# Rotated queries of the next head pair, computed among the score tiles of the pair before

## The chip, the cores and the metric

The kernel runs on one core of one Trainium2 chip. The time is in microseconds (us) of device time for one execution of the whole program. Three runs of the kernel before took 3044.96, 3050.83 and 3052.55 us; the median is 3050.83 us. A difference under 0.3% (about 9 us) can hardly be told from none with runs of this kind.

## The reference

The program is one inference step of a two-layer decoder over a prompt of 1024 tokens and eight sample tokens: an mLSTM layer, then a layer of multi-head latent attention, each followed by a gated MLP. The change touches only the attention of the prompt in the second layer:

```python
# cq = rms_norm(h @ w_dq, g_q): 384 features, all 16 heads share it and the latent ckv
q = (cq @ w_uq).reshape(bsz, s, 16, 64 + 32)
q_nope, q_pe = q[..., :64], apply_rope(q[..., 64:], pos)
k_nope = einsum('bkc,chd->bkhd', ckv, w_uk);  v = einsum('bkc,chd->bkhd', ckv, w_uv)
sc = einsum('bqhd,bkhd->bhqk', q_nope, k_nope) + einsum('bqhr,bkr->bhqk', q_pe, kpe)
p = softmax(where(k_pos <= q_pos, sc * ATT_SCALE, -inf))
o = einsum('bhqk,bkhd->bqhd', p, v)       # then x = x + gate * (o @ w_o)
```

## The kernel before, in words

Every weight and activation is held as two parts, a "head" and a "rest", and a product is three matmuls (head by head, rest by head, head by rest). GpSimd (POOL) splits the weights into their two parts.

The attention works through eight pairs of heads. Pair `p` holds head `2p` (e = 0) and head `2p + 1` (e = 1). Its steps on TensorE (PE) are written out in `pe_attention`, in this order:

- **The seam between pairs.** Three projections of 1024 tokens: `rope` (the 32 + 32 rotary features of both heads and their swapped copy, part 1 of the weights, three K tiles), `queries` (part 0, three K tiles) and `keys` (part 2, two K tiles). Between the second and third stand 36 small matmuls of eight columns for the sample tokens. Inside the first projection, behind its first K tile, stands `sums(2p - 1)`, the column sums of the probabilities of the previous pair's second head; it waits until POOL has added all of that head's probability tiles (`p_added`).
- **The merged steps.** Eight `max` tiles give the row maxima of head 2p. In even pairs they alternate with `values`, in odd pairs from 3 on with `out` (the output projection of earlier heads).
- **The score phase of head 2p, then that of head 2p + 1.** Score tile `j` (128 keys by up to 1024 queries, shorter by 128 with each j) is followed one tile later by its `product` with the values. In the phase of the first head the maxima of the second stand between them. In the phase of the second head only `sums(2p)` stands there, behind the second score tile.

All tiles but the products and sample queries go through a ring of three PSUM slots of 1024 columns. `ATT_STEPS` and `RING` list the steps in order; step F takes slot F mod 3 and waits until step F - 3 has been emptied (`ring_take`).

The other engines follow the same order:

- **VectorE (DVE)**: `row_inverse` (L1943, a reciprocal that empties `sums`), `rope` (L1965 and L1967 multiply the projection in PSUM by cosine and sine, L1975 adds the two results for each head, SBUF operands only), `rests` (L1980 and L1988, the rests of queries and keys, which empty their slots), `rope_samples` (L1997 to L2003), `normalize` (L1952), then the maxima (L2011) and the residual additions of `out` (L2023).
- **ScalarE (ACT)**: the heads of the queries (L1904), of the rotated queries (L1908) and of the keys (L1911), in the order q0, q1, rotated 0, k0, rotated 1, k1; then the exponentials of the score tiles (L1898).
- **POOL**: the rests of the rotated queries (L1573), the weight splits (L1523, L1525), and the addition of each probability tile to that of tile 0 (L1567). The weights of pair p + 1 are split between the additions of head 2p and those of head 2p + 1.

The exponentials of a head write tile 0 to a buffer of its own and the later tiles alternately to two buffers. So exponential `j` waits until POOL has added tile j - 2 (and PE has multiplied it).

Of the kernel before, what the change touches and what calls it, by code (L numbers as in the profile page):

```python
# [85 lines left out]
PAIRS, SPLIT_UNITS = MH // 2, []  # L86
# [22 lines left out]
def score_fills(p, e):  # L109

    h = 2 * p + e
    fills = [("scores", h, 0)]
    for j in range(NCK):
        if j < NCK - 1:
            fills.append(("scores", h, j + 1))
        if e == 0 and j < len(MAXES):
            at = sum(MAXES[:j])
            fills += [("max", h + 1, NCK - 1 - k) for k in range(at, at + MAXES[j])]
        if e == 1 and j == 0:
            fills.append(("sums", h - 1))  # L120
        fills.append(("product", h, j))
        if e == 0 and j == len(MAXES):
            fills.append(("turn", h + 1))
    return fills


def pair_steps(p):

    start = [("sums", 2 * p - 1)] if p else []
    return start + [("rope", p), ("queries", p), ("samples", p), ("keys", p)] + merged_fills(p) \  # L130
        + score_fills(p, 0) + [("convert", p - 1)] * (p > 0) + score_fills(p, 1)


# [41 lines left out]
def program(nc, t, ctx):  # L175
# [1311 lines left out]
    def filled(eng, step):  # L1487

        eng.wait_ge(ring_full, AT[step] + 1)
# [5 lines left out]
    def later(h, j):  # L1495

        return 7 * h + j - 1
# [32 lines left out]
    def pool_attention(L, N):  # L1530
        pool = nc.gpsimd
        fl(pool, T_DQ + 2)
        pool_split(("heads", 0), None)
        pool.wait_ge(lat_split, 2)
        pool.wait_ge(out_done, 16 * 6)
        cos = L["cos"]
        split_done(pool, ("heads", 0))

        def one(tile, r):
            n = r.stop - r.start  # L1540
            v = ones[r, :].unsqueeze(1).to_broadcast([n, NCK, P])
            pool.tensor_tensor(tile[r, :].rearrange("p (t q) -> p t q", q=P), v, v, ALU.mult).then_inc(rows_set, 1)

        def zero(tile, r):
            pool.tensor_tensor(tile[r, :], cos[r, 0:SEQ], cos[r, 0:SEQ], ALU.subtract).then_inc(rows_set, 1)

        one(N["kh"][0], AUG[0])
        for k, (tile, r) in enumerate(((N["ql"][0], AUG[0]), (N["kl"][0], AUG[0]), (N["qh"][1], slice(32, 64)),
                                       (N["kh"][1], slice(32, 64)))):
            pool.wait_ge(rows_set, k + 1)  # L1550
            zero(tile, r)
        pool.wait_ge(rows_set, 5)
        one(N["kh"][1], AUG[1])
        pool.wait_ge(rows_set, 6)
        zero(N["ql"][1], slice(32, 64))
        pool.wait_ge(rows_set, 7)
        zero(N["kl"][1], slice(32, 64))
        pool.wait_ge(rows_set, 8)

        def add(h):  # L1560
            p0 = N["p0"][h % 2]
            pool.wait_ge(pv_done, 8 * h + 1)
            for j in range(1, NCK):
                emptied(pool, ("scores", h, j))
                if j > 1:
                    pool.wait_ge(p_added, later(h, j))
                pool.tensor_tensor(p0[:, j * P:SEQ], p0[:, j * P:SEQ], probabilities(N, h, j), ALU.add)\  # L1567
                    .then_inc(p_added, 1)

        def rotated_rest(p):  # L1570
            for e in range(2):
                pool.wait_ge(rot_head, 2 * p + e + 1)
                pool.tensor_tensor(N["ql"][e][ROT[e], :], N["rot"][ROT[e], 0:SEQ], N["qh"][e][ROT[e], :].bitcast(F32),  # L1573
                                   ALU.subtract).then_inc(rot_rest, 1)
                pool.wait_ge(rot_rest, 2 * p + e + 1)
            if p:
                filled(pool, ("rope", p))
                pool.tensor_tensor(N["qh"][1][AUG[1], :], ident_row(AUG[1]), ident_row(AUG[1]), ALU.subtract)\
                    .then_inc(rows_reset, 1)
                pool.wait_ge(rows_reset, p)  # L1580

        for p in range(PAIRS):
            i = p // 2
            if p % 2 == 0:
                pool.wait_ge(smp_full, p + 1)
                for which in range(2):
                    pool_split(("values", i, which), None)
                split_done(pool, ("values", i, 1))
            rotated_rest(p)
            if p % 2 == 0:  # L1590
                add(2 * p)
                pool_split(("heads", p + 1), ("values", i, 3))
                add(2 * p + 1)
                pool.wait_ge(p_added, 7 * (2 * p + 2))
            else:
                pool_split(("out", i, 0), ("out", i - 1, KT - 1) if i else None)
                add(2 * p)
                if p < PAIRS - 1:
                    pool_split(("heads", p + 1), ("keys", p))
                add(2 * p + 1)  # L1600
                pool_split(("out", i, 1), ("out", i - 1, KT - 1) if i else None)
                split_done(pool, ("out", i, 1))
# [110 lines left out]
    def pe_attention(L, N):  # L1713
# [17 lines left out]
        def projection(step, part, p):  # L1731
            split_done(pe, ("heads", p))
            xh, xl = (ckh, ckl) if part == 2 else (cqh, cql)
            n = 2 if part == 2 else 3
            ring_take(step)
            for kt in range(n):
                if step[0] == "rope" and kt == 1 and p:
                    sums(2 * p - 1)
                mm = products(lambda c: ring_slot(step, 512, 512 * c), hi[0][:, 3 * part + kt, :],
                              lo[0][:, 3 * part + kt, :], xh[:, kt, :], xl[:, kt, :], HALVES, kt == 0, kt == n - 1)  # L1740
            mm.then_inc(ring_full, 1)
# [101 lines left out]
            mm.then_inc(ring_full, 1)  # L1843

        for p in range(PAIRS):
            projection(("rope", p), 1, p)
            projection(("queries", p), 0, p)
            samples(p)
            projection(("keys", p), 2, p)
            for step in merged_fills(p) + score_fills(p, 0) + score_fills(p, 1):  # L1850
                if step[0] == "max":
                    maxima(*step[1:])
                elif step[0] == "values":
                    values(*step[1:])
                elif step[0] == "out":
                    out(*step[1:])
                elif step[0] == "turn":
                    turn(*step[1:])
                elif step[0] == "scores":
                    scores(*step[1:])  # L1860
                elif step[0] == "product":
                    product(*step[1:])
                else:
                    sums(*step[1:])
        sums(MH - 1)
# [62 lines left out]
    def dve_attention(S, L, N):  # L1928
# [77 lines left out]
        def evict(step):  # L2006
            F = AT.get(step)
            if step[0] == "max":
                _, h, qt = step
                filled(dve, step)  # L2010
                dve.tensor_reduce(N["nm"][:, h % 2, qt:qt + 1], ring_slot(step, (qt + 1) * P), AX.X, ALU.max,  # L2011
                                  negate=True).then_inc(ring_free[F % 3], 1)
            elif step[0] == "turn":
                e = step[1] % 2
                filled(dve, step)
                dve.tensor_tensor(qh[e][AUG[e], :].rearrange("p (t q) -> p t q", q=P),
                                  ring_slot(step, P)[0:NCK].unsqueeze(1).to_broadcast([NCK, NCK, P]),
                                  ident[0:NCK, 0:NCK].unsqueeze(2).to_broadcast([NCK, NCK, P]),
                                  ALU.mult).then_inc(ring_free[F % 3], 1)
            elif step[0] == "out":  # L2020
                m = step[2]
                filled(dve, step)
                dve.scalar_tensor_tensor(x[:, m, 0:SEQ], ring_slot(step), mod[:, MODL + GT1 + m, 0:1],  # L2023
                                         x[:, m, 0:SEQ], ALU.mult, ALU.add).then_inc(ring_free[F % 3], 1)
            elif step[0] == "sums":
                row_inverse(step[1])
                normalize(step[1])
            elif step[0] == "convert":
                p = step[1]
                dve.wait_ge(at_head, p + 1)  # L2030
                dve.tensor_tensor(N["atl"][:, p % 2, :], N["att"], N["ath"][:, p % 2, :].bitcast(F32),
                                  ALU.subtract).then_inc(at_rest, 1)

        for p in range(PAIRS):
            if p:
                row_inverse(2 * p - 1)
            rope(p)
            rests(p)
            rope_samples(p)
            if p:  # L2040
# [598 lines left out]
```

## Time and profile before

| what | value |
|---|---|
| median of three runs | 3050.83 us |
| the profiled execution's own time | 3048.48 us |
| its span, first to last instruction | 3046.4 us |
| PE busy | 2810.0 us, 92% of the span |
| DVE busy | 1459.7 us, 48% |
| POOL busy | 1517.6 us, 50% |
| ACT busy | 608.3 us, 20% |
| mean granted TensorE clock | 0.959 |

A busy share is an average over the whole program. The eight pairs take about 540 us of it, from 1590 to 2130 us. In the rows below a time in the first column is counted from the start of the span; the second number is how long the row's instructions took together; what stands in brackets is how long the engine sat idle before them and what ended that.

### The profile page before, as it was taken

The numbers are of one execution on the slowest core, as the hardware profiler recorded it, in microseconds if no ns is written. First come the engines' busy times: TensorE is split into PE (matmuls) and PEld (weight loads), VectorE is DVE, ScalarE is ACT, GpSimd is POOL, SyncE is SP. The second block draws the span as 40 slices with busy tenths as digits, with TensorE's granted clock in tenths as the row PEclk, the third lists the DMA queues.
The fourth block names the chain that finished last, engine by engine and source line by source line (L and its number), as shares of the span: only waits on it lengthen the run. The fifth ranks groups of instructions, "written<-read, shape, count | busy, mean of one in ns | idle before, by whom it ended". The sixth has DMA issues, their size and how long they took to land.

```text
span 3046.4 us, 42732 instructions
## 1 busy us (share of the span) xinstructions
PE 2810.0 (92%) x16960; PEld 2539.9 (83%) x16960; DVE 1459.7 (48%) x2015; ACT 608.3 (20%) x773; POOL 1517.6 (50%) x1593
## 2 busy tenths in 40 slices
PE   5999999989999999998868999998779999999996
PEld 3888889879999999997855666666559999999996
DVE  3442423364444544444665564655345454454444
ACT  4312030340000000002442322222231001000002
POOL 3433332375555555556445645454125666566554
PEclk9999999999999999999878999999879999999998
DMA  5342424232222222221000000002331111111111
GB/s 211 112 120 98 106 82 120 57 107 90 69 75 70 69 76 83 76 69 45 30 32 14 25 9 23 9 23 59 103 85 42 48 48 48 48 41 48 48 41 65
DMA packets 93753, 199.90 MB, mean 66 GB/s; under 512 B 25210, under 2 KB 52218, under 8 KB 92830
## 3 DMA queue, kind: packets, MB, share of 16 engines
q1 hardware_dynamic: 91026, 196.27, 20.4%
q10 hardware_dynamic: 2640, 2.44, 0.3%
q8 instruction: 58, 0.95, 0.1%
q14 instruction: 29, 0.24, 0.0%
HBM read 188.07 MB, written 10.61 MB: 65 GB/s over the span
## 4 chain that ended last, share of the span: by engine, by line
PE 85%; DVE 6%; ACT 3%; SPq 2%; issue 1%; DMA 1%; POOL 1%; DVEq 0%; POOLq 0%; ACTq 0%
PE ps L635 68%; PE ps L1809 4%; PE ps L1830 3%; PE ps L594 1%; PE ps L1782 1%; PE ps L1761 1%; PE ps L616 1%; SPq L2059 1%; SPq L2058 1%; PE ps L1727 1%; SPq L2061 1%; PE ps L1212 1%; PE ps L1222 1%; PE ps L1203 0%; DMA ada_raw_start<-in_ada_units 0%
## 5 line engine op out<-in xcount | busy, mean ns | idle before, releaser
L555 POOL TENSOR_TENSOR w_hi<-w_raw,ones 128x256 fp32r<-128x256 f32 x684 | 520.2, 793 | 1054.2 <-PE ps L635 944.5
L560 POOL TENSOR_TENSOR w_lo<-w_raw,w_hi 128x256 fp32r<-128x256 f32 x684 | 622.3, 941 | 13.4
L635 PE MATMUL ps<-hn_head_f,w_hi 128*128 128x344 f32 x2112 | 451.1, 322 | 16.1 <-DVE hn_rest_f L800 16.1
L635 PE MATMUL ps<-hn_rest_f,w_hi 128*128 128x344 f32 x2112 | 448.7, 321 | 0.0
L635 PE MATMUL ps<-hn_head_f,w_lo 128*128 128x344 f32 x2112 | 447.5, 320 | 0.0
L635 PEld LDWEIGHTS ps<-hn_head_f,w_hi 128*128 128x128 f32 x2112 | 355.5, 189 | 27.4 <-issue 27.1
L635 PEld LDWEIGHTS ps<-hn_rest_f,w_hi 128*128 128x128 f32 x2112 | 357.1, 189 | 0.0
L635 PEld LDWEIGHTS ps<-hn_head_f,w_lo 128*128 128x128 f32 x2112 | 353.8, 188 | 0.0
L690 DVE SCALAR_TENSOR_TENSOR x<-ps,mod,x 128x688 f32<-128x688 f32 x208 | 194.2, 934 | 311.3 <-PE ps L635 311.3
L635 PE MATMUL ps<-h_head,w_hi 128*128 128x344 f32 x1056 | 225.5, 322 | 7.5 <-DVE h_rest L929 7.5
L635 PE MATMUL ps<-h_head,w_lo 128*128 128x344 f32 x1056 | 225.6, 322 | 0.0
L635 PE MATMUL ps<-h_rest,w_hi 128*128 128x344 f32 x1056 | 223.6, 320 | 0.0
L908 DVE TENSOR_SCALAR norm_buf_f<-a_ext,conv_w_now 128x1024 f32<-128x1024 f32 x44 | 43.5, 988 | 354.0 <-ACT a_ext L979 345.8
L1567 POOL TENSOR_TENSOR p_first<-p_first,p_later 128x896 f32<-128x896 f32 (+6 forms) x112 | 143.2, 1279 | 114.0 <-PE ps L1830 75.1
L635 PEld LDWEIGHTS ps<-h_head,w_hi 128*128 128x128 f32 x1056 | 178.2, 189 | 16.5 <-issue 8.4
L635 PEld LDWEIGHTS ps<-h_rest,w_hi 128*128 128x128 f32 x1056 | 178.6, 190 | 0.0
L635 PEld LDWEIGHTS ps<-h_head,w_lo 128*128 128x128 f32 x1056 | 177.7, 189 | 0.0
L986 ACT ACTIVATE h_head<-h_tmp 128x1032 fp32r<-128x1032 f32 x44 | 46.9, 1067 | 589.5 <-PE ps L635 504.6
L635 PE MATMUL ps<-hn_head_m,w_hi 128*128 128x344 f32 x600 | 139.6, 342 | 13.8 <-DVE hn_rest_m L800 8.6
L2011 DVE TENSOR_REDUCE neg_max<-ps 128x1 f32<-128x1024 f32 (+7 forms) x128 | 92.2, 752 | 87.6 <-PE ps L1784 87.1
L635 PE MATMUL ps<-hn_rest_m,w_hi 128*128 128x344 f32 x600 | 130.1, 326 | 0.0
L635 PE MATMUL ps<-hn_head_m,w_lo 128*128 128x344 f32 x600 | 130.1, 326 | 0.0
(416 smaller groups left out, 4455.6 us busy)
## 6 DMA issues: line engine op xcount, KB each, us to landing
w_raw<-in_w_units SPq DMA_DIRECT2D x187, 512.0 KB, 3.5
ada_raw<-in_ada_units SPq DMA_DIRECT2D x96, 512.0 KB, 4.3
ada_raw_start<-in_ada_units SPq DMA_DIRECT2D x16, 512.0 KB, 14.6
x<-in_x SPq DMA_DIRECT2D x8, 516.0 KB, 6.4
row_bcast<-row_scratch SPq DMA_DIRECT2D x4, 1032.0 KB, 6.0
out_y<-y_tiles SPq DMA_DIRECT2D x8, 516.0 KB, 3.0
state_s<-in_state_C SPq DMA_DIRECT2D x4, 1024.0 KB, 7.9
out_C_sample<-state_s SPq DMA_DIRECT2D x4, 1024.0 KB, 10.0
```

The source lines that it names most:

```text
L555: ins = pool.tensor_tensor(hi[s][:, k:k + 2, :], raw[u % 2][:, k:k + 2, :], ones[:, :].unsqueeze(1).to_broadcast([P, 2, P]), ALU.mult)
L560: ins = pool.tensor_tensor(lo[s][:, k:k + 2, :], raw[u % 2][:, k:k + 2, :], hi[s][:, k:k + 2, :].bitcast(F32), ALU.subtract)
L594: mm = nc.tensor.matmul(ps[q:q + 32, bank, :], sc[:, kt * NC9:kt * NC9 + 32], w[:, 4 * k:4 * k + 4, :].rearrange("p q c -> p (q c)"), star ...
L616: mm = pe.matmul(ps[:, bank, k * NC9:(k + 1) * NC9], ada_rows[g >= G_FF - 1][:, bank - 6, k * P:(k + 1) * P], sel[:, :], start=True, stop= ...
L635: mm = nc.tensor.matmul(out(c), w, v[:, a:b], start=(first and p_ == 0), stop=(last and p_ == 2))
L690: dve.scalar_tensor_tensor(x[:, m, 0:2 * CH].rearrange("p (c n) -> p c n", n=CH), v[:, 0:2, :], g, x[:, m, 0:2 * CH].rearrange("p (c n) -> ...
L908: S_dve.done(dve.tensor_scalar(cv[:, 0:SEQ], a[:, 2:2 + SEQ], w(2), w(3), ALU.mult, ALU.add))
L986: act.activation(F["hh"][:, f, :], F["htmp"][:, f, :], ACT.Copy).then_inc(hh_ready, 1)
L1567: pool.tensor_tensor(p0[:, j * P:SEQ], p0[:, j * P:SEQ], probabilities(N, h, j), ALU.add)\
L1809: pe.matmul(ring_slot(step, n, c), a[e][r, tk], b[e][r, q0 + c:q0 + c + n], start=(p_ == 0), stop=(p_ == 2 and c > 0))
L1830: mm = pe.matmul(ps[HALF[half], 6 + e, (t0 // 2) * P:512], N["v"][:, j, c:c + 64], tiles[:, t0 - j::2, :], start=(j == 0), stop=(j == NCK ...
L2011: dve.tensor_reduce(N["nm"][:, h % 2, qt:qt + 1], ring_slot(step, (qt + 1) * P), AX.X, ALU.max, negate=True).then_inc(ring_free[F % 3], 1)
```

## The change

The rope projection of pair p + 1 and its rotation on DVE move out of the seam. They now stand in the score phase of pair p's second head, behind its second score tile and the product of the second tile (`j == 1`). Pair 0 keeps its rope at the start; seven pairs are affected. In the seam, `sums(2p - 1)` is now issued inside `queries`, which is first there. POOL waits for `queries` instead of `rope` before it resets rows of the second query tile.

```diff
         fills.append(("product", h, j))
         if e == 0 and j == len(MAXES):
             fills.append(("turn", h + 1))
+        if e == 1 and j == 1 and p < PAIRS - 1:
+            fills.append(("rope", p + 1))
     return fills
 ...
     start = [("sums", 2 * p - 1)] if p else []
-    return start + [("rope", p), ("queries", p), ("samples", p), ("keys", p)] + merged_fills(p) \
+    if p == 0:
+        start = [("rope", 0)]
+    return start + [("queries", p), ("samples", p), ("keys", p)] + merged_fills(p) \
 ...
             if p:
-                filled(pool, ("rope", p))
+                filled(pool, ("queries", p))
 ...
-                if step[0] == "rope" and kt == 1 and p:
+                if step[0] == "queries" and kt == 1 and p:
                     sums(2 * p - 1)
 ...
         for p in range(PAIRS):
-            projection(("rope", p), 1, p)
+            if p == 0:
+                projection(("rope", 0), 1, 0)
             projection(("queries", p), 0, p)
 ...
+                elif step[0] == "rope":
+                    projection(step, 1, step[1])
 ...
+            elif step[0] == "rope":
+                rope(step[1])
 ...
             if p:
                 row_inverse(2 * p - 1)
-            rope(p)
+            else:
+                rope(0)
             rests(p)
```

On DVE, before, from the middle of a pair into the next seam (`att_rest` is the rest of the attention output, `row_inv` the reciprocal of `sums`, `sin` and `ada_raw_56` the two products of the rotation, `k_rot` the rotated queries, `ada_raw_57` the normalised output):

```order
L2031 TENSOR_TENSOR att_rest<-ada_raw_57,att_head 128x1024
L1943 RECIPROCAL row_inv<-ps 128x512
L1952 TENSOR_TENSOR ada_raw_57<-ps,row_inv 64x4x128 x2
L1943 RECIPROCAL row_inv<-ps 128x512
L1965 SCALAR_TENSOR_TENSOR sin<-ps,cos 64x1024
L1967 SCALAR_TENSOR_TENSOR ada_raw_56<-ps,sin 64x1024
L1975 TENSOR_TENSOR k_rot<-sin,ada_raw_56 32x1024 x2
L1980 SCALAR_TENSOR_TENSOR q_rest_184<-ps,q_head_182 64x1024
```

The same stretch of DVE after the change (its lines are numbered a few higher):

```order
L2040 TENSOR_TENSOR att_rest<-ada_raw_57,att_head 128x1024
L1950 RECIPROCAL row_inv<-ps 128x512
L1959 TENSOR_TENSOR ada_raw_57<-ps,row_inv 64x4x128 x2
L1972 SCALAR_TENSOR_TENSOR sin<-ps,cos 64x1024
L1974 SCALAR_TENSOR_TENSOR ada_raw_56<-ps,sin 64x1024
L1982 TENSOR_TENSOR k_rot<-sin,ada_raw_56 32x1024 x2
L1950 RECIPROCAL row_inv<-ps 128x512
L1987 SCALAR_TENSOR_TENSOR q_rest_184<-ps,q_head_182 64x1024
```

The four rotation instructions have moved ahead of the second reciprocal, that of the seam; the rests of the queries now follow that reciprocal at once.

On PE, before, at the seam: the last products of the second head, then the rope projection with `sums` (`p_first_192,ones`) behind its first K tile, then `queries`:

```order
L1830 MATMUL ps<-p_later_194,v_tokens 64x128
L635 MATMUL ps<-cq_head,w_hi_52 128x512 x2
L635 MATMUL ps<-cq_rest,w_hi_52 128x512 x2
L635 MATMUL ps<-cq_head,w_lo_54 128x512 x2
L1727 MATMUL ps<-p_first_192,ones 64x512 x2
L635 MATMUL ps<-cq_head,w_hi_52 128x512 x2
L635 MATMUL ps<-cq_rest,w_hi_52 128x512 x2
L635 MATMUL ps<-cq_head,w_lo_54 128x512 x2
```

On PE after the change, in the score phase: the product of the second tile (j = 1), the nine pairs of matmuls of the rope projection, and then the fourth score tile (j = 3; before, it stood right behind that product):

```order
L1834 MATMUL ps<-p_later_194,v_tokens 64x512
L639 MATMUL ps<-cq_head,w_hi_52 128x512 x2
L639 MATMUL ps<-cq_rest,w_hi_52 128x512 x2
L639 MATMUL ps<-cq_head,w_lo_54 128x512 x2
L639 MATMUL ps<-cq_head,w_hi_52 128x512 x2
L639 MATMUL ps<-cq_rest,w_hi_52 128x512 x2
L639 MATMUL ps<-cq_head,w_lo_54 128x512 x2
L639 MATMUL ps<-cq_head,w_hi_52 128x512 x2
L639 MATMUL ps<-cq_rest,w_hi_52 128x512 x2
L639 MATMUL ps<-cq_head,w_lo_54 128x512 x2
L1813 MATMUL ps<-q_head_183,k_head_187 128x512
```

Eighteen matmuls of 512 columns per pair change places. The seam keeps the same form with one projection less; ACT and POOL keep their order of instructions.

## Rows read from the trace of the kernel before

**Rows 1.** Eight pairs, window view: busy us of PE, PEld, DVE, ACT, POOL; granted clock

```profile
1590.00:2130.00 540.00, 493.41 (x2467) 349.10 (x2465) 302.13 (x297) 143.80 (x205) 271.68 (x174) 0.95 0.08 23
```

**Rows 2.** Longest wait of PE there: waiting line, releaser, total us, times, longest

```profile
PE ps L1782 <- DVE x L2023: 9.5, 6, 2.3
```

**Rows 3.** PE in order of time, seam ahead of pair 3

```profile
1755.31 0.73 PE L635 MATMUL ps<-cq_head,w_hi 128*128 128x512 f32 x2
...
1756.91 1.08 PE L1727 MATMUL ps<-p_first,ones 128*64 128x512 f32 x4
1757.92 0.74 PE L635 MATMUL ps<-cq_head,w_hi 128*128 128x512 f32 x2
1758.50 0.63 PE L635 MATMUL ps<-cq_rest,w_hi 128*128 128x512 f32 x2
...
1760.82 0.62 PE L635 MATMUL ps<-cq_head,w_hi 128*128 128x512 f32 x2
...
1769.32 0.63 PE L635 MATMUL ps<-ck_head,w_lo 128*128 128x512 f32 x2
...
1774.45 0.73 PE L635 MATMUL ps<-att_head,w_hi 128*128 128x512 f32 x2 [1.19 <-DVE k_rest L1988]
```

**Rows 4.** DVE in the same seam

```profile
1761.43 1.22 DVE L1965 SCALAR_TENSOR_TENSOR sin<-ps,cos 64x1024 f32<-64x1024 f32 x1
...
1771.04 1.22 DVE L1988 TENSOR_TENSOR k_rest<-ps,k_head 64x1024 fp32r<-64x1024 f32 x1 [2.14 <-ACT k_head L1911]
1773.17 1.23 DVE L1988 TENSOR_TENSOR k_rest<-ps,k_head 64x1024 fp32r<-64x1024 f32 x1 [0.91 <-ACT k_head L1911]
```

**Rows 5.** ACT in the same seam

```profile
1769.99 1.02 ACT L1911 ACTIVATE k_head<-ps 64x1024 fp32r<-64x1024 f32 x1 [1.66 <-PE ps L635]
```

**Rows 6.** PE, score phase of head 5 (pair 2): score tiles 3 and 5

```profile
1747.54 0.56 PE L1809 MATMUL ps<-q_head,k_head 128*128 128x512 f32 x2
...
1751.36 0.44 PE L1809 MATMUL ps<-q_head,k_head 128*128 128x384 f32 x1
```

**Rows 7.** Weight loads of PE there: the product of tile 7

```profile
1754.95 0.19 PEld L1830 LDWEIGHTS ps<-p_later,v_tokens 128*64 128x64 f32 x2 [0.24 <-ACT p_later L1898]
```

**Rows 8.** ACT there: exponentials of tiles 3, 4, 6 and 7

```profile
1748.93 0.70 ACT L1898 ACTIVATE p_later<-ps 128x640 f32<-128x640 f32 x1 [1.48 <-PE ps L1811]
1750.67 0.60 ACT L1898 ACTIVATE p_later<-ps 128x512 f32<-128x512 f32 x1 [1.04 <-PE ps L1811]
...
1753.45 0.38 ACT L1898 ACTIVATE p_later<-ps 128x256 f32<-128x256 f32 x1 [0.70 <-PE ps L1811]
1754.62 0.28 ACT L1898 ACTIVATE p_later<-ps 128x128 f32<-128x128 f32 x1 [0.79 <-PE ps L1811]
```

**Rows 9.** POOL there, grouped by line and shape: additions of tiles 3, 4, 5

```profile
L1567 POOL TENSOR_TENSOR p_first<-p_first,p_later 128x640 f32<-128x640 f32 x1 | 1.6, 1562 | 0.2 <-ACT p_later L1898 0.2
L1567 POOL TENSOR_TENSOR p_first<-p_first,p_later 128x512 f32<-128x512 f32 x1 | 1.3, 1278 | 0.1
L1567 POOL TENSOR_TENSOR p_first<-p_first,p_later 128x384 f32<-128x384 f32 x1 | 1.0, 1003 | 0.1
```

**Rows 10.** POOL in order of time: a weight split ahead of these additions, a rest

```profile
1741.76 3.23 POOL L1525 TENSOR_TENSOR w_lo<-w_raw,w_hi 128x1024 fp32r<-128x1024 f32 x1
...
1772.24 2.35 POOL L1573 TENSOR_TENSOR q_rest<-k_rot,q_head 32x1024 fp32r<-32x1024 f32 x1 [1.39 <-ACT q_head L1908]
```

**Rows 11.** The rotation's additions on DVE: shortest, median, longest ns; first, last start

```profile
L1975 DVE TENSOR_TENSOR k_rot<-sin,ada_raw x16: 1211/1217/2799, 1568.6 to 2056.9; 32x1024 f32<-32x1024 f32 x16
```

**Rows 12.** POOL in order of time beside the first pair's rotation

```profile
1567.80 1.88 POOL L1545 TENSOR_TENSOR k_head<-cos 32x1024 fp32r<-32x1024 f32 x1
1569.76 2.75 POOL L1542 TENSOR_TENSOR k_head<-ones 8x1024 fp32r<-8x1024 f32 x1
```

**Rows 13.** Seams ahead of pairs 2 and 4, window view as in rows 1

```profile
1690.00:1728.00 38.00, 32.57 (x170) 26.08 (x171) 22.26 (x24) 11.42 (x15) 16.08 (x11) 0.91 0.10 32
1834.00:1872.00 38.00, 33.56 (x164) 27.32 (x165) 22.29 (x24) 10.87 (x14) 15.34 (x11) 0.87 0.10 32
```

## Prediction

> **What bounds the kernel now.** I read the window of the eight pairs first. PE is busy for 493.41 of 540 us there and idle for 46.6 [rows 1]; the other engines are busy for at most 302.13. So a move can gain only by filling PE's idle time, and can lose by adding to it. PE's waits say where the idle time lies: the largest sum is 9.5 us, for the residual additions of `out` on DVE [rows 2], and it belongs to the seams. Next I followed one seam in order of time on three engines. PE starts at 1755.31, has the rope and `sums` done by 1760.82, and issues the last pair of the keys at 1769.32 without a wait; the first wait ends at 1774.45, 1.19 us long, for `k_rest`, which frees the keys' slot [rows 3]. DVE starts on that rest at 1771.04 after an idle 2.14 us, and on its second half after an idle 0.91 us, both times for ACT's key heads [rows 4]. ACT had itself been idle for 1.66 us until PE finished the keys [rows 5]. So PE waits, in the end, for a chain that starts when its own key projection ends: keys, ACT, `k_rest`, and what DVE does after that. The rotation (L1965 from 1761.43 [rows 4]) is long done when that chain starts. It is hidden now.
>
> **What leaves the seam.** Of PE's work, one projection of nine pairs of matmuls. Five pairs take from 1758.50 to 1760.82, 0.464 us each, and the first pair behind another kind of matmul takes 0.58 [rows 3]. `queries` takes the place of `rope` around `sums`, so nine plain pairs go: 9 x 0.464 = 4.2 us. Of DVE's, four steps of about 1.22 us [rows 4, 11], 4.9 us, of which nothing was on the path. What follows in the seam is the same chain behind the keys, 4.2 us nearer to the seam's start. The ring is no obstacle: behind the keys the next tile needs the slot of `sums`, then that of `queries`, then that of the keys, and of the three the keys' slot comes free last, as before. POOL's reset now waits for `queries`, which stands where `rope` stood and is filled well before the rotated rests that precede the reset on POOL. So the waits of PE in the seam stay what they are, and I count no gain there. What bounds this from the other side is PE's whole idle time, the 46.6 us of rows 1; the idle 2.14 us ahead of `k_rest` speaks for the zero.
>
> **What the score phase gets.** The same projection, entered once more from another kind of matmul: 0.58 + 8 x 0.464 = 4.3 us. The difference of 0.1 us per pair is all that the move itself costs PE: 7 x 0.1 = 0.8 us with the decimals kept. Its weights are in time: POOL's split for the next pair ends at 1741.76 + 3.23 = 1744.99 [rows 10], 2.5 us before the place at 1747.54 where the projection now starts [rows 6]. Were that cover gone, PE would wait there for the difference. The slot that rope takes in the ring is needed again by score tile 5: that tile comes at 1751.36 + 4.3 = 1755.7 [rows 6]. Rope is on PE from 1747.54 to about 1752.0 (the last pair is 0.63 long, as the keys' is [rows 3]), and DVE, free then, empties it with two steps of 1.22 us by 1754.5. That leaves 1.2 us.
>
> **The collision.** What costs is DVE's last two steps, the additions of L1975. They are due at 1754.5, and POOL is adding probability tiles then; in the seam POOL was idle. How these two engines get on is shown by the first pair, whose rotation lies beside POOL's work. Of 16 such additions the median is 1.217 us and the longest 2.799 [rows 11]; and of POOL's two operations there, the one of 1.88 us and the next of 2.75 [rows 12], the second is 0.87 longer. Read together: a DVE addition waits until POOL's running operation ends, and POOL's next one is held up by 0.87 us. Steps that read PSUM do not do that: `k_rest` at 1773.17 takes 1.23 us and POOL's rest beside it 2.35 [rows 4, 10], so the first two steps of the rotation cost POOL nothing. The Trainium skill, "SBUF — State Buffer", section "SBUF: two separate sides", says the same as a rule: a DVE operation with two SBUF inputs and a GpSimd operation lock the shared port for a whole instruction, and the other blocks. By that rule alone the collision below takes place; without it the sum would end at the 0.8 us above.
>
> Now in order of time, head 5, everything from score tile 3 on 4.3 us later than before. Exponential 3 ends at 1748.93 + 0.70 + 4.3 = 1753.9 [rows 8]; POOL adds tile 3 from 1754.0 to 1755.6 (1.562 [rows 9]). DVE's first addition waits until then and ends about 1756.7. The addition of tile 4 (exponential 4 ends at 1750.67 + 0.60 + 4.3 = 1755.6 [rows 8]) takes 1.278 + 0.87 and ends at 1757.8. DVE's second addition waits again. The addition of tile 5 takes 1.003 + 0.87 and ends at 1759.8 [rows 9]. Exponential 6 needs tile 4 added and was due at 1753.45 + 4.3 = 1757.75: nothing lost. Exponential 7 needs tile 5 added and was due at 1754.62 + 4.3 = 1758.9 [rows 8]: it starts at 1759.8, 0.9 us late. PE already waits for this exponential today (0.24 us at the weights of the product of tile 7 [rows 7]), so the 0.9 us goes into PE's path whole. `sums` in the seam stands 1.6 us behind the seam's start (1756.91 - 1755.31 [rows 3]) and stays covered.
>
> The bounds of this term: nothing, if DVE's steps fall into gaps of POOL (0 us); and 2.1 us, if each addition holds POOL for its whole 1.22 instead of 0.87 and the second PSUM step too costs POOL the 0.5 us by which it overlaps the addition of tile 3. I take 0.9, by the row of the same instruction. Below nothing there is no reason for a gain, as PE is busy all through that phase but for the 0.24.
>
> **The sum.** 7 pairs x (0.1 + 0.9) = 0.8 + 6.3 = 7.1 us. The profiled execution took 3048.48 us (a span of 3046.4 and 2.1 around it), which gives 3055.6. That execution was 2.35 us below the median 3050.83, so the forecast is 0.16% above the median. A difference under 0.3%, 9.2 us, cannot be told from none here; I forecast no change that can be told, on the slow side.
>
> **Rivals.**
> 1. *No collision.* DVE's additions find POOL idle. Then only 0.8 us is left: 3049.3. For it: POOL has gaps of 0.2 us between additions [rows 9], and the projection gives it 4.3 us to catch up. Against: tile 3's addition starts 0.5 us before DVE's is due, and 1.56 us is long.
> 2. *The collision is dearer, and the kernel slower.* The place is the same, exponential 7 behind POOL's additions. At the upper bound of 2.1 us: 7 x 2.1 + 0.8 = 15.5, 3064.0. It decides from (9.2 - 0.8) / 7 = 1.2 us per pair on (counted from the profiled execution; from 1.5 on against the median). For it: POOL's weight split of 3.23 us [rows 10] ran beside another DVE step with SBUF operands, so such delays are common here. Against: 0.87 in the row of the very instruction.
> 3. *The rotation was on the path after all*, and the seam shortens with DVE's 4.9 us. The most it can give is 7 x 4.9 = 34 us, about what PE waits for in the seams: 3055.6 - 34 = 3021. From 14 us of it on, 2 us per pair, it would be told from none (3041.6 against the median). Against: DVE and ACT both stand idle before the chain that PE waits for [rows 4, 5].
> 4. *TensorE's clock.* The seams ahead of pairs 2 and 4 are the same work, yet the granted clock is 0.91 in one and 0.87 in the other [rows 13], a mix of stretches at 1.2 and at 2.4 GHz behind PE's waits. 0.04 of 38 us is 1.5 us per seam that comes and goes. If all seven were like these two (0.11 below full clock on the mean) and came out at full clock, 7 x 38 x 0.11 = 29 us would go: 3027. Nothing in the change removes the waits after which the clock falls, so I use this as scatter: some 1.5 us x the root of 7 = 4 us either way. The Trainium skill, "TensorE: Matmul & The Clock Gate", section "What's actually happening", says that the clock follows PE's recent activity on a grid of its own that no kernel sets; the two clocks for one work in this trace agree.
>
> **How the numbers follow.** The forecast 0.46, rival 1 0.20, rival 2 0.20, rivals 3 and 4 together 0.14. With a scatter of 4 us, the forecast, 4.8 us above the median, passes 9.2 us in one case of seven: slower 0.07, inside 0.39. Rival 1, 1.5 us below the median, stays inside in 0.19 and goes below in 0.01. Rival 2, 13.2 us above, is slower in 0.17 and inside in 0.03. Rivals 3 and 4 mostly come only in part: faster in 0.11, inside in 0.03. That makes faster 0.12, same 0.64, slower 0.24. The forecast's own range is 3048 to 3063. The range for 8 in 10 takes in rival 1 with its scatter and the upper bound of the collision: 3043 to 3066. About 0.11 is left out below and 0.06 above.
>
> **What would show it.** Right: L1975's successor on DVE at about 2 us instead of 1.2 for 14 of 16, POOL's additions of tiles 4 and 5 of odd heads longer by 0.9, and PE idle for about 1 us seven times at the last product of odd heads, released by ACT. The waits for `k_rest` and the residual additions in the seams unchanged, with the seam itself 4.2 us shorter. Wrong: if those waits shrink (rival 3), if L1975 stays at 1.2 (rival 1), or if score tile 5 or the moved projection itself waits on PE, for DVE or for POOL's split.

## The result and the profile after

The changed kernel takes 3056.00 us (median of 19 runs, 3049.26 to 3062.08). The kernel before takes 3049.08 in 19 runs of the same series (3043.97 to 3053.01). The ratio is 1.0024, with a 95% interval of 1.0017 to 1.0031: slower by 6.9 us, which is less than the 0.3% set as "no change". With 19 runs on each side the interval still excludes 1. The profiled execution has a span of 3057.3 us at a granted clock of 0.958 (0.959 before).

The spans also differ in stages that the change doesn't touch, so I compare the stretch that holds it: from the start of the first product to the start of the last `sums`, as the view of the tile `p_first` gives them. It is 2128.2 - 1594.0 = 534.2 us before and 2142.2 - 1601.5 = 540.7 after, 6.5 us more.

PE's waits in the eight pairs, after (waiting line, releaser: total us, times, longest):

```profile
PE ps L1786 <- DVE x L2030: 9.5, 6, 2.3
...
PE ps L1786 <- DVE neg_max L2018: 8.4, 5, 4.5
PE ps L1765 <- DVE k_rest L1995: 6.5, 3, 2.2
PE ps L1834 <- ACT p_later L1905: 6.4, 7, 0.9
```

The last line is new: seven waits of about 0.9 us at a product, for an exponential of ACT. The residual additions are what they were, 9.5 in 6 times [rows 2]. So 6.4 of the 6.5 us stand in one line. The next three views show what stands behind it: the rotation's additions on DVE (shortest, median and longest ns), then POOL's additions of the probabilities by shape (busy us, mean ns over 16 heads), after the change and before it.

```profile
L1982 DVE TENSOR_TENSOR k_rot<-sin,ada_raw x16: 1989/2155/2799, 1576.2 to 2061.2; 32x1024 f32<-32x1024 f32 x16
```

```profile
L1571 POOL TENSOR_TENSOR p_first<-p_first,p_later 128x512 f32<-128x512 f32 x16 | 26.1, 1630 | 8.4 <-ACT p_later L1905 7.2
L1571 POOL TENSOR_TENSOR p_first<-p_first,p_later 128x640 f32<-128x640 f32 x16 | 24.9, 1556 | 35.1 <-ACT p_later L1905 34.7
L1571 POOL TENSOR_TENSOR p_first<-p_first,p_later 128x384 f32<-128x384 f32 x16 | 21.5, 1345 | 6.3 <-ACT p_later L1905 5.2
```

```profile
L1567 POOL TENSOR_TENSOR p_first<-p_first,p_later 128x512 f32<-128x512 f32 x16 | 20.5, 1279 | 8.4 <-ACT p_later L1898 7.2
L1567 POOL TENSOR_TENSOR p_first<-p_first,p_later 128x384 f32<-128x384 f32 x16 | 16.0, 999 | 6.3 <-ACT p_later L1898 5.2
```

The median of DVE's additions went from 1.217 to 2.155 us [rows 11]. Two of the 16 are the first pair's, which did not move and take 2.13 and 2.80 us as before; the 14 that moved take 1.99 to 2.19. Of POOL's, 128x640 is as before, while 128x512 and 128x384 grew from 1.279 and 0.999 to 1.630 and 1.345 on the mean of 16 heads. Only 7 heads are affected, so each of those additions is (1.630 - 1.279) x 16 / 7 = 0.80 and (1.345 - 0.999) x 16 / 7 = 0.79 us longer.

One head in order of time (head 5; start, us, instruction, and in brackets the idle time before it and its releaser): DVE, POOL, ACT and PE.

```profile
1759.58 1.22 DVE L1972 SCALAR_TENSOR_TENSOR sin<-ps,cos 64x1024 f32<-64x1024 f32 x1 [2.75 <-PE ps L639]
...
1762.09 4.23 DVE L1982 TENSOR_TENSOR k_rot<-sin,ada_raw 32x1024 f32<-32x1024 f32 x2
...
1779.52 1.22 DVE L1995 TENSOR_TENSOR k_rest<-ps,k_head 64x1024 fp32r<-64x1024 f32 x1 [2.33 <-ACT k_head L1918]
```

```profile
1761.46 7.20 POOL L1571 TENSOR_TENSOR p_first<-p_first,p_later 128x640 f32<-128x640 f32 x5 [4.41 <-ACT p_later L1905]
```

```profile
1760.68 0.70 ACT L1905 ACTIVATE p_later<-ps 128x640 f32<-128x640 f32 x1 [5.68 <-PE ps L1815]
...
1765.36 0.38 ACT L1905 ACTIVATE p_later<-ps 128x256 f32<-128x256 f32 x1 [0.86 <-POOL p_first L1571]
1767.29 0.28 ACT L1905 ACTIVATE p_later<-ps 128x128 f32<-128x128 f32 x1 [1.55 <-POOL p_first L1571]
```

```profile
1767.62 0.43 PE L1834 MATMUL ps<-p_later,v_tokens 128*64 128x128 f32 x2 [0.91 <-ACT p_later L1905]
1767.99 0.72 PE L639 MATMUL ps<-cq_head,w_hi 128*128 128x512 f32 x2
...
1782.93 0.74 PE L639 MATMUL ps<-att_head,w_hi 128*128 128x512 f32 x2 [1.19 <-DVE k_rest L1995]
```

DVE's two additions take 4.23 us instead of 2.4, and POOL runs five additions without a gap. Exponential 3 stands 1760.68 - 1748.93 = 11.75 us later on the clock than before [rows 8]. Moved by that, exponential 6 is 0.16 us late and exponential 7 0.92 us, and PE waits 0.91 for the last one. The seam, from its first projection to the wait for `k_rest`, is 1782.93 - 1767.99 = 14.94 us instead of 1774.45 - 1755.31 = 19.14 [rows 3]: 4.20 shorter. The waits in it, 1.19 of PE and 2.33 of DVE, are about the same as before [rows 3, 4].

### The profile page after: what moved, and what is told of

Read it like the earlier page. It is cut to its first block, busy times and chain, and to the rows that moved or that the text cites. A ratio compares the mean times of both kernels' runs of the same rounds, so it can differ in the third digit from the quotient of the medians.

```text
span 3057.3 us, 42732 instructions
## 1 busy us (share of the span) xinstructions
PE 2816.6 (92%) x16960; PEld 2543.7 (83%) x16960; DVE 1471.5 (48%) x2015; ACT 608.3 (20%) x773; POOL 1528.7 (50%) x1593
## 4 chain that ended last, share of the span: by engine, by line
PE 85%; DVE 5%; ACT 3%; POOL 2%; SPq 2%; issue 2%; DMA 1%; POOLq 0%; DVEq 0%; ACTq 0%
PE ps L639 69%; PE ps L1813 4%; PE ps L1834 2%; PE ps L598 1%; POOL p_first L1571 1%; PE ps L1786 1%; PE ps L1765 1%; PE ps L620 1%; SPq L2068 1%; SPq L2071 1%; SPq L2069 1%; PE ps L1731 1%; PE ps L1226 1%; PE ps L1216 1%; PE ps L1207 0%
## 5 line engine op out<-in xcount | busy, mean ns | idle before, releaser
L1571 POOL TENSOR_TENSOR p_first<-p_first,p_later 128x896 f32<-128x896 f32 (+6 forms) x112 | 154.6, 1380 | 140.8 <-PE ps L1834 73.8
```

## The experiments

"Stretch" is the one defined above. "PE busy" is PE's busy time in the window view between the ends of that stretch; stretch less PE busy is PE's idle time. PE's work in the stretch is the same in all kernels, so this column shows what the granted clock did to it. Each ratio is against runs of the kernel before on the same chip; the other columns come from one profiled execution each.

| kernel | ratio [95%] | stretch, us | PE busy, us | PE waits for ACT at a product, us |
|---|---|---|---|---|
| before | 1 | 534.2 | 488.8 | none |
| after | 1.0024 [1.0017, 1.0031] | 540.7 | 489.0 | 6.4 |
| e11_adds_from_psum | 1.0000 [0.9991, 1.0009] | 534.3 | 489.2 | none |
| e1_adds_at_seam | 1.0012 [1.0003, 1.0021] | 538.0 | 490.6 | none |
| e3_rope_behind_product4 | 1.0021 [1.0012, 1.0030] | 540.5 | 491.8 | none |
| e2_adds_before | 1.0042 [1.0028, 1.0056] | 541.5 | 490.9 | 6.6 |
| e6_keys_first | 0.9956 [0.9942, 0.9970] | 520.8 | 487.3 | none |
| e7_before_keys_first | 0.9919 [0.9906, 0.9931] | 509.0 | 482.0 | none |
| e8_keys_first_at_product1 | 0.9944 [0.9931, 0.9958] | 517.1 | 482.4 | 6.4 |
| e9_adds_at_seam_samples_early | 0.9965 [0.9953, 0.9978] | 523.8 | 486.8 | none |
| e10_before_samples_early | 0.9935 [0.9921, 0.9949] | 514.0 | 481.1 | none |

**e1_adds_at_seam**: the projection and its two PSUM steps stay in the score phase; DVE's additions go back to the seam.

```diff
             S.sync()
+            if p == 0:
+                rotate(p)
+
+        def rotate(p):
             if p:
                 dve.wait_ge(rot_rest, 2 * p)
 ...
             if p:
                 row_inverse(2 * p - 1)
+                rotate(p)
```

> The changed kernel, but VectorE's two additions of the rotation (two SBUF operands each) go back to the seam, behind the reciprocal of the sums; the projection and the two multiplications, which read PSUM, stay in the score phase. Theory 1 (collision: each addition holds up GpSimd's next addition of probabilities by 0.87 us, so the exponential of tile 7 and PE's last product come 0.9 us late): the additions take 1.2 us again, GpSimd's additions of tiles 4 and 5 take 1.28 and 1.00, PE's wait for the last exponential (6.4 us in seven times) is gone, ratio to before 1.0003. Theory 2 (the pause itself: the projection holds back tile 3 by 4.3 us, and GpSimd, starved and then flooded, falls behind whatever VectorE does): the wait of 6 to 7 us stays, ratio 1.0024.

The waits for ACT at a product are gone, but the ratio is 1.0012, above the 1.0003 of the move alone, which its interval only just reaches. The stretch grew by 3.8 us: PE's idle time by 2.0, its busy time for the same work by 1.8. In the waits of this kernel and of the kernel before, the row maxima differ:

```profile
PE ps L1786 <- DVE neg_max L2022: 11.1, 4, 4.0
```

```profile
PE ps L1782 <- DVE neg_max L2011: 8.4, 4, 4.0
```

That is 2.7 us more. In the seam ahead of pair 2, DVE and POOL of e1_adds_at_seam, then the same of the kernel before:

```profile
1713.31 1.40 DVE L2014 TENSOR_TENSOR q_rot_samples<-rot_a_samples,rot_b_samples 32x8 f32<-32x8 f32 x2
```

```profile
1709.70 4.80 POOL L1577 TENSOR_TENSOR q_rest<-k_rot,q_head 32x1024 fp32r<-32x1024 f32 x2
```

```profile
1709.51 0.48 DVE L2003 TENSOR_TENSOR q_rot_samples<-rot_a_samples,rot_b_samples 32x8 f32<-32x8 f32 x2
```

```profile
1705.02 4.76 POOL L1573 TENSOR_TENSOR q_rest<-k_rot,q_head 32x1024 fp32r<-32x1024 f32 x2
```

Two additions of 32x8 elements, which stand between the keys' last rest and the row maxima, now wait for POOL's rotated rest: it ends at 1714.50, the first of them was due at 1713.31. Before, POOL's rest ended at 1709.78, 0.27 us after they were due. At the seams ahead of pairs 4 and 6 it is the same, 1.38 and 1.37 us instead of 0.50: together 2.7 us. By these rows the collision was not gone, it had moved. Why PE's busy time grew was not tried.

**e3_rope_behind_product4**: the whole rotation three tiles later, behind product 4 of the odd head.

```diff
-        if e == 1 and j == 1 and p < PAIRS - 1:
+        if e == 1 and j == 4 and p < PAIRS - 1:
```

> The changed kernel with the rope projection and rotation behind the product of tile 4 instead of tile 1. Theory 1: the two VectorE additions are due at the time when GpSimd ends the last tile, so at most tile 7's addition is stretched, which the sums in the seam cover by 1.6 us: PE's wait for the last exponential is gone, ratio to before 1.0003. Theory 2: the pause holds back tiles 5 to 7 in the same way, the wait stays at 4 to 7 us, ratio 1.0015 to 1.0024.

Again no wait for ACT at a product, and again not the ratio of the move alone: 1.0021. Ahead of pairs 2, 4 and 6 the rotation's two additions now meet POOL's weight splits and take 3.30 us each, which theory 1 had not foreseen. In the seam ahead of pair 2, DVE and POOL:

```profile
1695.63 6.63 DVE L1982 TENSOR_TENSOR k_rot<-sin,ada_raw 32x1024 f32<-32x1024 f32 x2
...
1711.08 2.09 DVE L2010 TENSOR_TENSOR q_rot_samples<-rot_a_samples,rot_b_samples 32x8 f32<-32x8 f32 x2
```

```profile
1695.48 2.38 POOL L1527 TENSOR_TENSOR w_hi<-w_raw,ones 128x1024 fp32r<-128x1024 f32 x1
1697.93 3.25 POOL L1529 TENSOR_TENSOR w_lo<-w_raw,w_hi 128x1024 fp32r<-128x1024 f32 x1
...
1711.08 1.89 POOL L1582 TENSOR_TENSOR q_head<-ones 8x1024 fp32r<-8x1024 f32 x1
```

DVE works without a gap between its two rows. So the samples' additions come after POOL's rests here and start together with its next step, the reset of 8x1024: 2.09 us instead of 0.48, and 1.94 instead of 0.50 at the seams ahead of pairs 4 and 6, together 4.5 us more. PE's waits for the row maxima grew by 3.4 us (11.8 against 8.4), and so did its idle time in all; its busy time for the same work grew by 2.9, at a granted clock of 0.94 against 0.95. Idle and busy time together are the 6.3 us by which the stretch grew. What each of the two collisions costs, and what lowered the clock, I did not separate.

**e2_adds_before**: the kernel before, with the same collision put in by hand; two additions of 32x1024 beside POOL's, whose values nobody reads.

```diff
+                if step[0] == "sums" and p < PAIRS - 1:
+                    filled(dve, ("scores", 2 * p + 1, 4))
+                    for e in range(2):
+                        r = slice(32 * e, 32 * e + 32)
+                        S.link(dve.tensor_tensor(tb[r, :], ta[r, :], tb[r, :], ALU.add))
```

> The kernel before, nothing moved, but with two additional VectorE additions (32x1024, two SBUF operands, result unused) in the score phase of seven odd heads, released by score tile 4, when GpSimd is adding tile 3. Theory 1: they take 2 to 2.8 us instead of 1.2, GpSimd's additions behind them are 0.87 us longer, PE waits about 0.9 us seven times for the exponential of tile 7, 6 us in all, ratio to before 1.0020. Theory 2: VectorE has idle time there, so nothing: no such wait, ratio 1.0000.

```profile
PE ps L1830 <- ACT p_later L1898: 6.6, 7, 1.1
```

The wait is there, without any move: the additions alone make it. They take 1.94 us on the mean of 14. The ratio, 1.0042 from 5 runs, is above what 6.6 us give (1.0022). The stretch in the profile grew by 7.3 us (1.0024), of which 5.2 are idle time of PE and 2.1 busy time for the same work. Why the runs are higher than the profile stays open.

**e11_adds_from_psum**: the change with everything in its place, except that each addition reads one operand from an idle PSUM bank. PE takes that bank for the next sample queries only once the additions are done.

```diff
                 pe.wait_ge(o_free, 2 * p - 1)
+                pe.wait_ge(rot_sum, 2 * p + 2)
 ...
-                dve.tensor_tensor(rot[ROT[e], 0:SEQ], ta[r, :], tb[r, :], ALU.add).then_inc(rot_sum, 1)
+                if p:
+                    dve.tensor_tensor(rot[ROT[e], 0:SEQ].rearrange("p (a b) -> p a b", a=2),
+                                      ps[r, 6, :].unsqueeze(1).to_broadcast([32, 2, 512]),
+                                      tb[r, :].rearrange("p (a b) -> p a b", a=2), ALU.add).then_inc(rot_sum, 1)
+                else:
+                    dve.tensor_tensor(rot[ROT[e], 0:SEQ], ta[r, :], tb[r, :], ALU.add).then_inc(rot_sum, 1)
```

> The change, but from the second pair on VectorE's two additions of the rotation take their first operand from an idle PSUM bank instead of SBUF. They keep place, size and type, so that only their use of SBUF differs; the rotated queries of 7 pairs are therefore other numbers than the reference's. Theory A (the price of the change is that a VectorE step with two SBUF operands and GpSimd's additions of the probabilities stop each other): the additions take about 1.2 us each instead of 2.0 to 2.8, GpSimd's 128x512 and 128x384 are back at 1.28 and 1.00 us, TensorE's 6.4 us of waits for ScalarE in the odd heads are gone, and the ratio is 1.0003, bounds 0.9996 to 1.0012. Theory B (the price is the extra 4.3 us of work in the score phase, which pushes the exponentials back, and the stretched additions only go along with it): the waits stay near 6.4 us and the ratio near 1.0024.

The additions on DVE, and POOL's by shape:

```profile
L1984 DVE TENSOR_TENSOR k_rot<-ps,ada_raw x14: 1215/1216/1217, 1620.2 to 2044.2; 32x1024 f32<-32x1024 f32 x14
```

```profile
L1571 POOL TENSOR_TENSOR p_first<-p_first,p_later 128x512 f32<-128x512 f32 x16 | 20.5, 1280 | 8.4 <-ACT p_later L1906 7.3
L1571 POOL TENSOR_TENSOR p_first<-p_first,p_later 128x384 f32<-128x384 f32 x16 | 16.0, 999 | 6.3 <-ACT p_later L1906 5.2
```

All of theory A: 1.216 us each with no scatter, POOL as before, no wait for ACT, a stretch of 534.3 us against 534.2, a ratio of 1.0000. The move by itself costs nothing that these runs can tell; the whole price of the change is that these steps take both operands from SBUF beside POOL's. The Trainium skill, "SBUF — State Buffer", section "SBUF: two separate sides", states that rule (both operands in SBUF: one engine blocks the other for an instruction); these rows agree, with 1.22 us here and 1.99 to 2.19 with both operands in SBUF. POOL's additions lost 0.80 us each to it, less than the 1.22 that DVE's addition takes alone.

**e6_keys_first**: e3 with the order of the seam turned round. The keys are projected first, then queries and samples; ACT and DVE follow, so that the keys' rests run beside the projection of the queries, and `sums` is issued inside `keys`. The cut shows the order of the steps; PE, ACT and DVE are rewritten to match.

```diff
-    return start + [("queries", p), ("samples", p), ("keys", p)] + merged_fills(p) \
+    return start + [("keys", p), ("queries", p), ("samples", p)] + merged_fills(p) \
 ...
```

> As the one before (rope behind the product of tile 4), and in the seam the keys are projected first, then queries and sample queries, with the heads on ScalarE and the rests on VectorE in that order. The reading of the trace is that PE's waits in the seam start at the end of the key projection: k head 0, rotated head 1, k head 1, k rest 1, 5 us in a row. With the rotation early and the keys first, two query heads and rests are all that follows the last projection. By that reading the wait for k_rest goes and the chain behind it is some 2 to 3 us shorter per seam: 14 to 20 us less, ratio to before 0.9935 to 0.9955. The rival is that the tail of VectorE (sample queries, normalisation, first maxima) sets the wait whatever comes ahead of it: then the waits for maxima and residual additions grow by what k_rest gives up, ratio 1.000.

It takes 3033.01 us, faster than both kernels; the interval of its ratio reaches the range expected. Of the waits for `k_rest`, some 12 us in the kernel before, 5.0 are left, and 5.0 us of waits for `q_rest` are new. Two runs take its parts apart.

**e7_before_keys_first**: that order in the kernel before, with the rotation left in the seam.

```diff
-    return start + [("rope", p), ("queries", p), ("samples", p), ("keys", p)] + merged_fills(p) \
+    return start + [("rope", p), ("keys", p), ("queries", p), ("samples", p)] + merged_fills(p) \
 ...
```

> The kernel before, with the rotation left in the seam, and only the order of the two other projections turned round: keys, then queries and samples, on TensorE, ScalarE and VectorE. Theory A (the gain of e6_keys_first, ratio 0.9956, is the order's alone, since the keys' rests then run under the projection of the queries): 0.9955, bounds 0.994 to 0.997, with the 9.5 us of waits for x down to about 5.5 as there. Theory B (the order pays only when rope has left the seam): 0.999 to 1.001.

**e8_keys_first_at_product1**: that order and the change, with the rotation where the change puts it.

```diff
-        if e == 1 and j == 4 and p < PAIRS - 1:
+        if e == 1 and j == 1 and p < PAIRS - 1:
```

> e6_keys_first, but with rope at the place of the change (behind the second score tile of the odd head) and no longer behind product 4. Theory A (the collision of VectorE's two additions with GpSimd's costs what it costs in the change, 0.9 us of TensorE's time at each of 7 odd heads): ratio 0.9956 + 6.3/3048 = 0.9977, bounds 0.9965 to 0.999, with a TensorE wait for ScalarE at the last product of about 6.4 us in 7 times. Theory B (the place makes no difference once the keys come first): 0.9956.

PE's waits for `k_rest` in the kernel before, then the waits of e7 and of e8:

```profile
PE ps L1761 <- DVE k_rest L1988: 6.5, 3, 2.2
...
PE ps L635 <- DVE k_rest L1988: 3.6, 3, 1.2
PE ps L1782 <- DVE k_rest L1988: 2.1, 1, 2.1
```

```profile
PE ps L1761 <- POOL w_lo L1525: 5.6, 3, 2.1
PE ps L1782 <- DVE x L2023: 5.6, 6, 1.0
PE ps L1782 <- DVE neg_max L2011: 4.2, 1, 4.2
```

```profile
PE ps L1834 <- ACT p_later L1905: 6.4, 7, 0.9
PE ps L1765 <- POOL w_lo L1529: 6.2, 3, 2.1
PE ps L1786 <- DVE x L2030: 5.6, 6, 1.0
PE ps L1786 <- DVE neg_max L2018: 4.5, 1, 4.5
```

e7 is the best kernel of the study, 3023.68 us, and beyond the bounds that I gave it. All three waits for `k_rest` are gone, those for the row maxima and the residual additions are 4.2 and 3.9 us shorter, and one for a weight split of POOL, 5.6, is new: PE's idle time in the stretch falls by 18.4 us, its busy time for the same work by 6.8. The lists of e7 and e8 differ mainly in the change's own line, 6.4 us in 7 times, and the two medians by 7.3 us, a factor of 1.0024: the price of the change is about the same in this order as in the old one. My theory A for e8 set that price on top of e6; it belongs on top of e7. The place behind product 4 (e6) has no wait for ACT at a product, but its stretch is 3.7 us longer than that of e8. PE's idle time in it is 1.2 us shorter and its busy time for the same work 4.9 us longer, at a granted clock of 0.95 against 0.96. Why stays open, and the intervals of the two ratios overlap.

**e10_before_samples_early** and **e9_adds_at_seam_samples_early**: the kernel before, and e1, with the samples' rotation ahead of the keys' rests on DVE, and the copy of the sample queries that it needs ahead of the rotated heads on ACT.

```diff
                 else:
                     S.done(ins)
+            rope_samples(p)
             for e in range(2):
                 dve.wait_ge(k_head, 2 * p + e + 1)
 ...
             rests(p)
-            rope_samples(p)
 ...
```

> The kernel before with that same reordering of the samples' rotation: the reference for e9_adds_at_seam_samples_early. In the kernel before its two additions take 1.92 to 1.95 us at the 4 seams ahead of pairs 1, 3, 5 and 7 and 0.48 to 0.50 at the other 3, all of it between the keys' last rest and the row maxima. Theory A (that stretch is on TensorE's path): 4 x 1.44 + 7 x 1.0 = 12.8 us less at most, ratio 0.9958 to 0.998. Theory B (TensorE waits in the seams for the keys' rests, which come before it, and not for what follows): 1.000.

> e1_adds_at_seam, and the samples' small rotation put in front of the keys' rests on VectorE (its eviction in front of the rotated heads on ScalarE). In e1_adds_at_seam its two 32x8 additions took 1.40 us at the seams ahead of pairs 2, 4 and 6, where the kernel before has 0.48, because they fell beside GpSimd's rotated rest: 3 x 0.9 = 2.7 us, and its ratio of 1.0012 is 2.7 us above the 1.0003 of the move alone. Theory A (those additions are what was left over of e1_adds_at_seam): this kernel is 1.0003 against e10_before_samples_early, bounds 0.9996 to 1.0010. Theory B (the rest is something else, such as the granted clock): 1.0012 against it.

e10 gains more than I held possible: 20.2 us in the stretch. The waits for x fell from 9.5 to 2.7 us and those for the row maxima from 8.4 to 2.0, 13.2 together. The rest is busy time; the stretch in the window view (columns as in [rows 1]), before and e10:

```profile
1594.00:2128.20 534.20, 488.82 (x2443) 345.73 (x2443) 300.04 (x295) 141.97 (x202) 269.92 (x174) 0.95 0.08 23
```

```profile
1598.20:2112.20 514.00, 481.09 (x2445) 339.42 (x2443) 300.12 (x295) 141.84 (x202) 269.88 (x174) 0.97 0.08 24
```

PE's idle time fell by 12.5 us. The granted clock rose from 0.95 to 0.97, and the same matmuls took 7.7 us less. That the shorter waits raised the clock is argued from these rows; no run changes one without the other.

e9 is not e10 plus the move: it is 3037.15 us against 3028.91, so theory A's number failed, and theory B's with it: the ratio of the two medians is 1.0027. Its longest wait and, ahead of pair 2, DVE and POOL:

```profile
PE ps L1765 <- DVE k_rest L2000: 11.9, 3, 4.0
```

```profile
1702.85 2.25 DVE L2015 TENSOR_TENSOR q_rot_samples<-rot_a_samples,rot_b_samples 32x8 f32<-32x8 f32 x1
1705.24 2.48 DVE L2000 TENSOR_TENSOR k_rest<-ps,k_head 64x1024 fp32r<-64x1024 f32 x2
```

```profile
1702.72 4.77 POOL L1577 TENSOR_TENSOR q_rest<-k_rot,q_head 32x1024 fp32r<-32x1024 f32 x2
```

The second of the same small additions, started 0.13 us after POOL's rest, lasts until the first half of that rest is done and now holds up both `k_rest` behind them. In e10 they take 0.34 us there, and its wait in this line is 6.5 us. Three times 1.8 is the 5.4 us between the two. Other waits are 1.3 us shorter, so PE's idle time is 4.1 us longer than in e10, and its busy time 5.7: together the 9.8 us by which the stretches differ. So theory A's cause is there, in a place where my kernel had not removed it, and the busy time, in which a lower clock would show (theory B), adds the larger share.

## Why the prediction was right

- *No gain in the seam.* It became 4.20 us shorter, as worked out, and its waits stayed. e11 is the clean test: it has the shorter seam without the collision, and is 1.0000.
- *The move itself, 0.8 us in all.* The stretch of e11 is 0.1 us longer than that of before. Both are below what the runs resolve, so this term is neither shown nor refuted.
- *The collision, 0.9 us per odd head.* Measured: 0.91 at head 5, 6.4 in seven. The path to it was the one described: additions of DVE at 1.99 to 2.19 us instead of 1.22, POOL's tiles 4 and 5 longer by 0.80 and 0.79 (0.87 taken), exponential 7 late by 0.92, PE waiting for it. The 0.87 was the difference of two POOL steps of different shape, 32x1024 and 8x1024 [rows 12], and those rows alone do not show that the second takes 1.88 us undisturbed; it does (the same shape takes 1.89 us in the seam ahead of pair 3 of the kernel before), but the prediction did not show it. A small miss: exponential 6 was expected on time and is 0.16 us late, hidden. That DVE's first addition waits for the end of POOL's running one is consistent with the durations, and was not tried by itself. That two SBUF operands are the cause is shown by e11, and that the additions suffice by e2.
- *The sum, 7.1 us.* Measured 6.5 in the stretch and 6.9 between the medians. The forecast of 3055.6 came out at 3056.0. That these meet within 0.4 us is luck in part: the sum starts from one execution of 3048.48 us where the 19 runs have a median of 3049.08, single runs spread over 9 us and more, and the sum itself is 0.2 to 0.6 us too large.
- *The rivals.* No collision: refuted by the new wait. Dearer: refuted by 0.91 against the 1.2 at which it decides. The rotation on the path: refuted by e11. Clock: PE's busy time for the same work is 489.0 us against 488.8, no part of the result.
- *What it passed over.* I took "the same chain behind the keys" as fixed. It contains two 32x8 additions whose duration, 0.5 or 1.9 us, hangs on what POOL does. The change happens to leave them as they were (0.48 to 0.50 at three seams, 1.92 to 1.94 at four); e1 and e3, which I meant to be free of collisions, met it there, and e3 met POOL's weight splits as well. And the chain was worth far more than the question I was asked: 20 us for moving those small steps, 25 for the order of two projections.

## What to carry to other kernels

Before you move a vector step beside work of GpSimd, look at where its operands lie: with both in SBUF, price the collision from a row where the two already meet, and follow the delay to whoever waits for the delayed engine. A step of 0.15 us can wait as long as its neighbour runs, so the small steps of a critical chain need the same look, and after every shift of timing again. When a wait is for the end of a chain, first try the order of the work that starts the chain: here that gave 0.8%, while the move of a step that nobody waited for gained nothing by itself (e11) and lost where it met POOL.

## What I had not expected of the hardware

- A VectorE addition of 32x8 elements, 0.15 us alone, took 2.25 us when it started 0.13 us behind a GpSimd step of 32x1024 (2.36 us, e9), and 1.73 to 1.90 us beside GpSimd's reset of 8x1024 (1.89 us, before and e3). The delay goes by the neighbour's length, not by its own.
- The same 32x1024 addition with one operand in PSUM took 1.215 to 1.217 us in all 14 cases, beside the same GpSimd work that stretched it to between 1.99 and 2.19.
- Fewer waits went with a higher clock: where TensorE's idle time fell by 12.5 us (e10), the granted clock rose from 0.95 to 0.97 and the same matmuls took another 7.7 us less.
